# A decoder block with an expert layer: expert quanta shared out anew among its stages

**Profiler page.** The page is one execution under the profiler, slowest core; times in us unless marked ns, Lnnn a source line. Parts: engine busy times, 40 slices in busy tenths (PEclk is TensorE's granted clock), DMA queues, the critical chain, the costliest instruction groups (busy, mean ns, idle before and its releaser), DMA issues.

```text
span 4982.8 us, 51998 instructions
## 1 busy us (share of the span) xinstructions
PE 4192.9 (84%) x19476; PEld 2578.4 (52%) x19476; DVE 2543.0 (51%) x6173; ACT 664.9 (13%) x1420; POOL 2255.6 (45%) x2052
## 2 busy tenths in 40 slices
PE   8998998878889888899889888899989755666666
PEld 7876867755456576545456576555557431000000
DVE  2522028877533588645533588655543386444420
ACT  0212011112100121111210111122210010000000
POOL 0000001145755323567665323466665445777765
PEclk8989998899989998989999999999999876666689
DMA  4311444468999766889899766788899777999998
GB/s 147 115 43 47 141 157 150 133 223 277 342 350 379 286 221 233 292 302 337 304 349 378 296 219 223 274 310 315 298 328 356 291 246 272 402 409 406 407 374 346
DMA packets 371337, 1367.54 MB, mean 274 GB/s; under 512 B 41360, under 2 KB 45712, under 8 KB 364176
## 3 DMA queue, kind: packets, MB, share of 16 engines
q0 software_dynamic: 294912, 1073.87, 58.9%
q1 hardware_dynamic: 75024, 286.15, 16.1%
q10 hardware_dynamic: 1152, 4.19, 0.2%
HBM read 1359.85 MB, written 4.19 MB: 274 GB/s over the span
## 4 chain that ended last, share of the span: by engine, by line
PE 50%; DVE 16%; POOL 14%; DMA 11%; issue 7%; ACT 2%; DVEq 0%; PEldq 0%; PEld 0%; SPq 0%; ACTq 0%; POOLq 0%
PE PS L441 49%; DMA ARENA<-in_v,ARENA 9%; POOL ARENA L1599 7%; POOL ARENA L1589 7%; DVE ARENA L1091 3%; ACT ARENA L826 1%; PE PS L733 1%; DVE ARENA L1386 1%; DMA ARENA<-in_wout 1%; DVE ARENA L1271 1%; DVE ARENA L1276 1%; DVE ARENA L1330 1%; DVE ARENA L1263 1%; DVE ARENA L1235 1%; DVE ARENA L1489 1%
## 5 line engine op out<-in xcount | busy, mean ns | idle before, releaser
L441 PE MATMUL PS<-ARENA 128*128 128x256 f32 (+7 forms) x15184 | 3429.3, 462 | 698.2 <-DMA ARENA<-in_v,ARENA 448.0
L441 PEld LDWEIGHTS PS<-ARENA 128*128 128x128 f32 (+3 forms) x15184 | 2043.9, 176 | 1947.7 <-DMA ARENA<-in_v,ARENA 1002.4
L1589 POOL DMA_INDIRECT ARENA<-in_u,ARENA x1024 | 1164.8, 1137 | 2259.8 <-DVE ARENA L1091 1206.5
L1091 DVE CUSTOM_DVE_ANT_0 ARENA<-ARENA 128x1024 f32<-128x1024 f32 x1024 | 1224.5, 1219 | 334.2 <-DMA ARENA<-in_u,ARENA 333.1
L1599 POOL DMA_INDIRECT ARENA<-in_v,ARENA x1024 | 1090.6, 1065 | 449.1 <-issue 248.0
L826 ACT ACTIVATE ARENA<-PS 128x256 f32<-128x256 f32 (+6 forms) x608 | 261.2, 442 | 2645.3 <-PE PS L441 2642.1
L1489 DVE TENSOR_REDUCE ARENA<-PS 128x1 f32<-128x144 f32 (+7 forms) x128 | 99.2, 775 | 628.2 <-PE PS L441 628.0
L441 PE MATMUL PS<-ARENA,ckvn 128*128 128x128 f32 (+1 forms) x1536 | 202.4, 280 | 9.8 <-ACT ARENA L986 9.2
L441 PE MATMUL PS<-krT,ARENA 64*128 64x512 f32 (+3 forms) x448 | 195.1, 516 | 0.0
L441 PE MATMUL PS<-ckvn,ARENA 128*128 128x512 f32 (+2 forms) x512 | 179.9, 472 | 7.0 <-ACT ARENA L826 5.9
L441 PEld LDWEIGHTS PS<-ARENA,ckvn 128*128 128x128 f32 (+1 forms) x1536 | 172.1, 178 | 21.5 <-ACT ARENA L986 11.5
(11 more groups left out here) (147 smaller groups left out, 1914.3 us busy)
## 6 DMA issues: line engine op xcount, KB each, us to landing
ARENA<-in_whg SPq DMA_DIRECT2D x144, 512.0 KB, 4.7
ARENA<-in_wmix SPq DMA_DIRECT2D x96, 512.0 KB, 6.6
ARENA<-in_wmix SPq DMA_DIRECT2D x32, 1024.0 KB, 5.6
ARENA<-in_wpq SPq DMA_DIRECT2D x64, 512.0 KB, 4.9
ARENA<-in_wh SPq DMA_DIRECT2D x64, 448.0 KB, 5.2
ARENA<-in_u,ARENA POOLq DMA_INDIRECT x1024, 6.6
ARENA<-in_v,ARENA POOLq DMA_INDIRECT x1024, 6.6
ARENA<-in_wc SPq DMA_DIRECT2D x28, 512.0 KB, 7.9
```

The costliest lines, as they stand in the source:

```text
L441: return pe.matmul(out, lhsT, rhs, start=start, stop=stop, skip_group_check=True)
L1091: dve.tensor_tensor_reduce(UR[slot], UR[slot], HB2[B // NB % 2][:, B % NB, :], 1.0, 0.0, ALU.mult, ALU.add, GA[B % 2][:, k:k + 1]).then_in ...
L1589: pool.indirect_dma_start(UR[n % NU], None, a["u"], bass.IndirectOffsetOnAxis(ap=EIDX2[part % 2][:, B % NB, k:k + 1], axis=0)).then_inc(go ...
```

**Starting point.**

- time, median of 3: 4983.81 us (4973.58 to 4983.83)
- profiled execution: 4984.61 us, span 4982.8 us
- TensorE busy: 4192.9 us (84%)
- VectorE busy: 2543.0 us (51%)
- ScalarE busy: 664.9 us (13%)
- GpSimd busy: 2255.6 us (45%)
- gathers (software DMA queue): 1073.87 MB, 58.9% of 16 engines' span
- all other reads of HBM: about 286 MB
- DMA over the span: mean 274 GB/s

**Reference program.**

```python
mixed = (sigmoid(ga) * ya + sigmoid(gb) * yb) @ w_out
h = layer_norm(ALPHA * h + mixed, ln1_gain, ln1_bias)
# peer_ffn: experts (T, 128) from a product-key ranking, gates by softmax
u = take(u_table, experts)                  # 128 rows of 1024 per token
a = einsum('tkd,td->tk', u, h)
act = gelu(a) * gates
ffn = einsum('tk,tkd->td', act, take(v_table, experts))
out = layer_norm(ALPHA * h + ffn, ln2_gain, ln2_bias)
```

**Patch.**

`QUOTA` holds the quanta of each stage for parts 1 to 3 and for the last ranking (part 4). The norms go from 14, 14 and 12 to 6, 6 and 4, the mixings from 48, 46 and 44 to 46, 44 and 28, attention from 140, 142 and 146 to 150, 152 and 152, and the last ranking from 48 to 66. Parts 1 and 2 still sum to 256; part 3 now sums to 238, so `goal` adds up the quotas of the parts before.

```diff
-QUOTA = {1: (44, 10, 140, 48, 14), 2: (44, 10, 142, 46, 14), 3: (44, 10, 146, 44, 12), 4: (48,)}
+QUOTA = {1: (44, 10, 150, 46, 6), 2: (44, 10, 152, 44, 6), 3: (44, 10, 152, 28, 4), 4: (66,)}
...
     n = 0 if stage == "rank" else STAGES.index(stage)
-    return TOK * (part - 1) - SPARE + sum(QUOTA[part][:n]) + int(x * QUOTA[part][n])
+    return sum(sum(QUOTA[i]) for i in range(1, part)) - SPARE + sum(QUOTA[part][:n]) + int(x * QUOTA[part][n])
```

**After the run.** Slower: a run takes 0.62% more time than it did.

The changed kernel takes 5013.80 us (median of 7, 5002.25 to 5040.53), the kernel before 4983.83 us (median of 7, 4973.58 to 4999.98). The ratio is 1.0062, with a 95% interval of 1.0037 to 1.0087: slower by 30 us.

The account below looks back on a forecast made before the run. It took the first two mixings as DMA-limited, the last mixing as held by TensorE's 155 us, and attention's rest mostly on TensorE. Norms -42, mixings -27, attention +32 and ranking +25 gave -12 us: 4972 us, between 4930 and 5012.

Parts of the forecast that it names:

- -42 us (norms): Three norms: TensorE's wait for v rows goes and output projection loads meet less traffic, about 14 us gained each.
- -27 us (mixings): Mixings: the last gains 16 us, the first two, limited by the DMA, gain 5.5 us each.
- +32 us (attention): Three attentions: an added quantum costs between 0.85 and 2.8 us; 12, 13 and 7 us lost for ten, ten and six.
- +25 us (last ranking): Last ranking: 2.25 more quanta a head put two dots ahead of TensorE's gather, about 3 us a head lost.
- nothing for the tail: Tail: it still begins at quantum 804, so only the stages up to the last ranking count.
- The slower case: Attention: each added quantum costs a busy gather path's 2.8 us, 73 us instead of 32, giving 5013 us; slower's chance 0.25.
- TensorE's floor of 155 us: Last mixing: with sixteen quanta fewer TensorE still needs 155 us, so 159 us expected instead of 175, 16 us gained.

Follow-up runs that it names:

- a second trace: The changed kernel run again with its code unchanged: 5019.67 us, ratio 1.0058 to the kernel before.
- the kernel with 148 quanta: Against the kernel before, eight quanta moved from each norm to the attention of the same part, mixings and last ranking kept: 5015.42 us, ratio 1.0053.

**Why the prediction was wrong.**

It said 4972 us (4930 to 5012) by a sum of -42 us (norms), -27 us (mixings), +32 us (attention), +25 us (last ranking) and nothing for the tail. Measured were 5013.80 us, just outside the range.

**The main cause is attention.** The prediction took 26 more quanta there for 32 us: a price between TensorE's 0.85 us and the DMA's 2.8 us a quantum. Its three stages took 26.2, 22.0 and 25.2 us more, 73 us in all, and 87 us in a second trace. With only 24 quanta moved from the norms to attention, attention took 75 us more, the norms 41.6 us less, and the kernel was slower by 0.53% (0.34% to 0.73%). With only sixteen quanta moved from the last mixing to the ranking, the three attentions, untouched, repeated within 3.3 us. This is the step that failed.

**The slower case named the size but not the reason.** It priced each added quantum at the 2.8 us of a busy gather path, 73 us, which gives 5013 us. That it meets the total is luck: the tail took 26 us more than it allowed for, and the mixings and hgrn stages gave back about as much. In the third attention that path was not what bound: six more quanta cost 25 us, 4.2 us each, while the DMA's share there was 0.84. Attention works 32 items to a stage (one head, 128 queries each), each cut into four steps, behind which TensorE does the v rows that have come due. Its losses lie at few of them:

- Third attention, items 6 and 7: 35.1 us before, 51.6 us changed. Every 64 quanta a new half block of output rows starts, with six v rows in one step and two more soon after; it came to lie so that the six and the two fall in neighbouring steps. With the stage begun two quanta earlier in the stream, and its 152 quanta kept, the two items took 36.2 us. The next such start, in items 20 and 21, took 33.3 us before and 40.5 us changed (45.9 us with the stage begun earlier). All the rest of the stage took 1.5 us more: nearly its whole loss of 25.2 us stands at these two places, and the six quanta themselves cost next to nothing.
- First attention, items 10 to 19, in which TensorE does no v rows yet: 96.5 us before, 112.3 us changed, with the same work for TensorE. Its granted clock is 1.00 (2.4 GHz) before and 0.86 changed, and 0.86 of 112.3 us is 96.6 us: the lower clock is the whole difference. These are the two stretches, kernel before and then changed kernel (busy time by stretch):

```profile
1155.40:1251.90 96.50, 84.60 (x433) 57.10 (x432) 72.29 (x151) 21.02 (x59) 55.15 (x43) 1.00 0.82 276
```

```profile
1147.50:1259.80 112.30, 99.24 (x432) 64.45 (x432) 76.16 (x159) 21.51 (x60) 65.33 (x51) 0.86 0.79 264
```

TensorE's timelines show one longer wait ahead of it, kernel before and then changed:

```profile
1160.97 1.57 PE L441 MATMUL PS<-ARENA 128*128 128x128 f32 x10 [1.28 <-DVE ARENA L1473]
```

```profile
1154.36 1.57 PE L441 MATMUL PS<-ARENA 128*128 128x128 f32 x10 [2.42 <-DVE ARENA L1473]
```

With 4.69 quanta an item instead of 4.375, one step holds two dots ahead of the copy out of PSUM (L1473) that TensorE waits for. The wait of 1.28 us becomes 2.42 us; some 13 us behind it the clock falls to half (1.2 GHz) for 6.8 us, and it falls again every 20 to 24 us, each time 2.7 to 2.8 us behind the end of a wait of 0.93 or 0.86 us that both kernels have. The falls are in five of the six traces with 148 or 150 quanta in this stage and in none of the three with 140. But that wait decides nothing by itself. In the sixth trace, with the same wait of 2.42 us, there was one fall of 3.4 us, and the ten items took 99.3 us. In the kernel with 148 quanta the falls began with no wait over 1.28 us in the 55 us ahead of them. So it is shown that the clock makes these 16 us, and that the falls go with the fuller quota; what sets them off and keeps them coming is open. The Trainium skill, "TensorE: Matmul & The Clock Gate", "What's actually happening", says that the array runs at half rate by default and that activity releases it; the falls in a nearly busy stage here agree with a gate that can close again.

- First attention, items 20 to 30, in which v rows are gathered too: 148.5 us before, 160.5 us changed, for 12 more gathers (106 against 94) and 36 more matmuls, at a DMA share of 0.95 and 0.97. This is what the prediction allowed for the stage, 12 us; that it is the busy gather path here is argued and not shown.

What the ten quanta of the second attention pay for is left open; they cost 22 us and, in three more traces with the same quotas in parts 1 and 2, 31 to 33 us. The 2.8 us of the gather path is not excluded there. With every two-input dot replaced by a one-input sum of the same length, which frees most of GpSimd's gather issues of their hold-ups beside VectorE (below), they still cost 16 us, so hold-ups are at most part of it.

**The tail.** The prediction said that it begins at quantum 804 as before, and so doesn't count. It took 589.8 and 576.5 us instead of 564.1 us, for the same quanta: the change's second loss, up to 26 us. The prediction put nothing in its sum for this. GpSimd's issue of a gather is held up while one of VectorE's two-input dots runs: the same 434 issues kept GpSimd busy for 26.2 us longer. The changed kernel's stream stays longer in the course in which they meet. With dots of a quarter of the length in the tail it took 558.1 us, with one-input sums of full length 556.7 us. With 64 or 66 quanta in the ranking ahead of it and dots in full, four traces have 577 to 590 us; with 48 quanta, two have 564 us. That the fuller ranking sends the stream into the slow course is supported by these six and not shown: in two of the four nearly all of the first hundred quanta of the tail went at the fast pace. TensorE's granted clock is lower in the slow course as well (0.62 against 0.66), but it follows: GpSimd never waits for it there. The Trainium skill, "SBUF — State Buffer", "Who interferes with whom", says that a VectorE instruction with two SBUF inputs contends with a GpSimd instruction that reads SBUF. The traces agree: 1.86 us instead of 0.94 us for an issue caught by a dot, 0.94 us beside a one-input sum, and 0.94 us beside two-input instructions that read one input from PSUM. A one-input scaling from SBUF to SBUF holds an issue up as well: 1.35 us beside one of 912 columns.

**What was right.** The norms: 42 us expected, 45 us measured, and the wait for v rows at their end is gone as said. The last ranking: 25 us expected, 28 us measured (31 us in the second trace), for 18 quanta. The last mixing: TensorE's floor of 155 us was named and 159 us expected, 154.1 us measured, so 20 us gained for 16 us. The first two mixings gave 13.7 and 7.5 us where 5.5 us each were expected, so the mixings' term was too small, 41 us against 27 us, on the side that makes the miss in attention larger. Not all of that is the price of quanta: in the kernel with eight quanta moved from each norm to attention, the second mixing gave the same 7.5 us with its quota untouched, and the third took 6.7 us more.

**What to carry to other kernels.**

A background stream that is cut into steps need not have one price per unit: the third attention lost 24 us at four of its 32 items and 1.5 us in all the rest. What it costs depends on where its rare long steps fall, and on what the clock does; compare two traces with different quotas item by item, and not the bounds of the engines' averages. An offset moves the long steps without changing a quota, but all of them at once: two quanta took 15.4 us from one place here and put 5.4 us on another. And when a stage with unchanged work changes its length, compare the durations of single instructions there: here the whole 26 us stood in GpSimd's busy time.

**What the runs showed of the hardware that was not expected.**

- A gather's issue on GpSimd takes 0.94 us, and one that begins while a VectorE instruction with two inputs in SBUF runs ends 0.8 us after that instruction (4380.93 us, where the dot ended at 4380.13 us). A scaling with one full-width input in SBUF and its output there holds an issue up too (1.35 us beside one of 912 columns); reciprocals, sums, and two-input instructions that read one input from PSUM do not (0.94 us). Over the kernel before, replacing 1024 two-input dots by one-input sums of equal length took GpSimd's busy time from 2255.6 to 1964.2 us and the kernel from 4987 to 4880 us, 107 us that neither engine's share shows as a limit. The second attention alone fell from 559.0 to 518.0 us.
- The gathers and dots of the tail, with the same work, went at either of two paces, 2.56 or 2.7 to 2.85 us a quantum, and kept it for dozens of quanta.
- TensorE's granted clock fell to half in a stage in which it was busy for 88% of the time, and made ten items 16% longer at the same matmuls. No wait of TensorE there was longer than 2.42 us.
